# Storing the SSM states in four transfers and reordering VectorE inside the head-pair loop of a hybrid decoder step

## The chip, the cores and the metric

One Trainium2 chip, all 8 cores, each running the same program on its own share of the tokens. The metric is the device time of the slowest core, in microseconds (us). The cores do not talk to each other while the program runs. The engines of a core are called PE (TensorE, matrix products), VectorE (DVE in rows), ScalarE (ACT), GpSimd (POOL) and SyncE (SP, which only issues loads). A row that names "PEld" is TensorE loading its stationary operand.

## The reference

A decoder trunk of two layers takes one step over a prompt of 512 tokens and 8 samples of 8 tokens each, in float32. Layer 0 is half a SwiGLU, a Mamba-2 mixer, half a SwiGLU; layer 1 is half a SwiGLU, windowed attention, half a SwiGLU. The change lies in the mixer, whose 32 heads of 64 dimensions have a state of 128 numbers per dimension:

```python
z, xbc, dt_raw = split(h @ w_in)
xc = silu(conv_b + sum(xin[:, k:k + L] * conv_w[k] for k in range(4)))   # causal conv over x, B, C
xs, bm, cm = split(xc)
# h_t = exp(dt_t a) h_{t-1} + dt_t B_t x_t^T,   y_t = C_t h_t            # chunked scan, state h is an output
y = (y + d_skip * xs) * silu(z)
y = y * rsqrt(mean(y * y over a group of 512) + eps) * gate_norm
out = y @ w_out
```

The final states `h` and the last three rows ahead of the conv are outputs too.

## The kernel before, in words

Every engine has its own program, written out by hand, and the programs wait for each other only on semaphores. Within one engine the order of the code is the order of execution, so an instruction that waits holds everything behind it.

**Weights.** They come as 512 KB units of 128 x 1024 numbers, in the order of use. SyncE loads a unit into a slot of `wraw` (three slots until the mixer's heads are done, seven more after that, when `y_step` has reached its last count); ScalarE rounds it (`split_hi`, L858, into `whi`); the rest (`wlo`) is the difference, made by VectorE (`split_lo`, L1239) or, for the units of the mixer's loop, by GpSimd in two halves of 512 columns (L1702). PE multiplies with both. `whi` and `wlo` have four buffers each.

**The mixer.** After dt, B and C, a loop runs over 16 pairs of heads, p = 0 to 15. While pair p is scanned, pair p + 1 is projected. The programs of one turn, in order:

- PE: first half of x's projection for p + 1; `turn_x(p)` (L582, five transposes of x); the second half; `states(p)` (L595, which waits for the products `xdd` and `xdt`); z's projection for p + 1 (L486, L487); `outputs(p)` (L612 to L618, which wait for the state `hst` of `chain(p)`).
- VectorE: `conv_in(p+1)` (L1315 to L1320); `chain(p)` (L1403, L1408); `later_taps` (three L1325 on `cacc`); `evict_z(p+1)` (L1433, L1435, into `yall`); `conv_gate` (L1334, L1336, into `xs`); `end_states(p)` (four L1415); for some pairs `keep_group_sum` (L1443) and `low_y` (two L1448); `weighted(p+1)` (five L1380); `masked_decays` (L1394, L1395); `gated(p)` (L1421, L1422, L1424, L1427); `z_gate(p+1)` (L1439).
- ScalarE: `hst` (L1058); the conv's first tap (L910); `exponentials` ; `z_side` (L991, which copies half of z out of PSUM); `conv_act` (L917, tanh of `cacc` into `th`); `z_act` (L995, tanh of z, after `evict_z`); `split_hi` for two units (L858); `high_y` for some pairs; `square(p)`.
- GpSimd: `load_rows` (a DMA); `keep_rows`; `add_square`; `normed_y` for some pairs; `split_lo` for two units, which is four halves of L1702.

`low_y` falls in pairs 6, 7, 10, 11, 14 and 15, `keep_group_sum` in 4, 8 and 12, `normed_y` in 5, 6, 9, 10, 13 and 14. After the loop the output projection (16 units, "out") runs. GpSimd issues two stores there, on its own DMA queue: the conv's rows and the states `hends`, 2 MB in one transfer; both count on `mixer_stored`, which later stages wait for.

Of the kernel before, what the change touches and what calls it, by code (L numbers as in the profile page):

```python
# [141 lines left out]
NSPLIT = 4  # L142
# [62 lines left out]
def build(nc, w, x_in, params, consts, att_consts, dt_params, dt_mask, conv_state, ssm_state_t, cache_kt, cache_v, cache_head,  # L205
          cache_kv, final_gain, y_out, ssm_out, conv_out, kv_out, kv_kept_out, cum_rows):
    with ExitStack() as ctx:
# [640 lines left out]
        def _(act):  # L848
# [170 lines left out]
            def mixer():  # L1019
                act.wait_ge(norm_sum, NORM["dt"] + 1)  # L1020
                act.activation(rstd[:], bank[NORM_BANK], ACT.Ln, scale=1.0 / D_MODEL, bias=eps[:]).then_inc(log_ready, 1)
                act.wait_ge(log_ready, 1)
                act.activation(rstd[:], rstd[:], ACT.Exp, scale=-0.5).then_inc(rstd_ready, 1)
                split_hi(PLAN["dt"] + NSPLIT)
                act.wait_ge(conv_prm, 1)
                for c in range(2 * GROUPS):
                    i0 = 0 if c < GROUPS else LATE
                    split_hi(PLAN["b"] + c + NSPLIT)
                    if c == 4:
                        keep_dt()  # L1030
                    first_tap(c, NX + c, TILE["b"] + c, i0)
                    if c == 0:
                        softplus(0)
                    if c == 1:
                        softplus(1)
                    conv_act(c, i0)
                keep_cumulated()
                n, m = PLAN["xz"], TILE["xz"]
                keep_b(0)
                split_hi(n + NSPLIT)  # L1040
                keep_b(1)
                first_tap(conv_of(0), 0, m)
                keep_b(2)
                exponentials(0)
                z_side(0)
                conv_act(conv_of(0))
                split_hi(n + 1 + NSPLIT)
                z_act(0)
                keep_b(3)
                for p in range(NX):  # L1050
                    more, nx = p < NX - 1, 2 * p + 2
                    if not more:
                        split_hi(PLAN["out"] + NSPLIT)
                        split_hi(PLAN["out"] + NSPLIT + 1)
                    act.wait_ge(s_ready, p + 1)
                    if p:
                        act.wait_ge(ssd_done, p)
                    act.activation(hst[:, 0, :], bank[5][:, 0:P], ACT.Copy).then_inc(first_state, 1)  # L1058
                    if more:
                        first_tap(conv_of(p + 1), p + 1, m + nx)  # L1060
                    if p == NX - 2:
                        split_hi(n + nx + NSPLIT)
                    if more:
                        exponentials(p + 1)
                        z_side(p + 1)
                        conv_act(conv_of(p + 1))
                        z_act(p + 1)
                        if p < NX - 2:
                            split_hi(n + nx + NSPLIT)
                        split_hi(n + nx + 1 + NSPLIT)  # L1070
                    else:
                        split_hi(PLAN["out"] + NSPLIT + 2)
                    if p in GROUP_NORMS:
                        group_rms(GROUP_NORMS.index(p))
                    high_y(normed_tiles(p))
                    square(p)
                split_hi(PLAN["out"] + NSPLIT + 3)
                group_rms(GROUPS - 1)
                split_hi(PLAN["out"] + NSPLIT + 4)
                high_y(range(NX - 4, NX))  # L1080
# [134 lines left out]
            residual("down0", 3, G_MIX, 0)  # L1215
            mixer()
            residual("out", 2, G_FFN2, LATE)
            act.wait_ge(mixer_stored, 32)
            gate_up("gu1", 1, LATE, hBhi)
            residual("down1", 3, G_KV, LATE)  # L1220
            key_value()
# [11 lines left out]
        def _(dve):  # L1233
# [217 lines left out]
            def mixer():  # L1451
# [41 lines left out]
                for p in range(NX):  # L1493
                    more, nx = p < NX - 1, 2 * p + 2
                    if more:
                        dve.wait_ge(units_done, n + nx + 1)
                        conv_in(conv_of(p + 1), p + 1, m + nx)
                    if not more:
                        split_lo(PLAN["out"] + NSPLIT)
                    chain(p)  # L1500
                    if more:
                        later_taps(conv_of(p + 1), p + 1)
                        evict_z(p + 1)
                        if p:
                            dve.wait_ge(x_turned, p)
                        conv_gate(conv_of(p + 1), xs[(p + 1) % 2])
                    dve.wait_ge(ssd_done, p + 1)
                    end_states(p)
                    if p in GROUP_NORMS:
                        keep_group_sum(GROUP_NORMS.index(p))  # L1510
                    low_y(normed_tiles(p - 1))
                    if more:
                        weighted(p + 1)
                        masked_decays(p + 1, (p + 1) // 4)
                    gated(p)
                    if more:
                        z_gate(p + 1)
# [156 lines left out]
            residual("down0", 3, G_MIX, XSPLIT["dt"], 0, 0.5)  # L1674
            mixer()
            residual("out", 2, G_FFN2, XSPLIT["gu1"], LATE, 1.0)
            dve.wait_ge(mixer_stored, 32)
            gate_up("gu1", 1, LATE, hBlo, hBhi)
            residual("down1", 3, G_KV, XSPLIT["kv"], LATE, 0.5)
            key_value()  # L1680
# [15 lines left out]
        def _(pool):  # L1696
# [62 lines left out]
            def normed_y(tiles):  # L1759
                for t in tiles:  # L1760
                    g = t // 4
                    pool.wait_ge(grstd, g + 1)
                    pool.tensor_tensor(yall[:, t, :], yall[:, t, :], gsum[:, g, :], ALU.mult).then_inc(yn_ready, 1)

            def mixer():

                pool.wait_ge(units_done, PLAN["dt"])
# [19 lines left out]
                for p in range(NX):  # L1787
                    more, nx = p < NX - 1, 2 * p + 2
                    if p + 2 < NX:
                        load_rows(p + 2)  # L1790
                    if more:
                        keep_rows(conv_of(p + 1), p + 1, TILE["xz"] + nx)
                    if p:
                        add_square(p - 1)
                    normed_y(normed_tiles(p))
                    if more:
                        for u in range(2):
                            split_lo(PLAN["xz"] + nx + u + NSPLIT)
# [1 line left out]
                add_square(NX - 1)  # L1800
                pool.wait_ge(conv_saved, NCONV)
                pool.dma_start(conv_out, crows[:]).then_inc(mixer_stored, 16)
                pool.wait_ge(h_step, 7 * NX)
                pool.dma_start(ssm_out, hends[:]).then_inc(mixer_stored, 16)

            def attention_inputs():
                pool.wait_ge(mixer_stored, 32)
                pool.wait_ge(units_done, PLAN["gu1"])
                pool.dma_start(attc[:], att_consts).then_inc(att_loaded, 16)
                pool.dma_start(Kcache[:], cache_kt).then_inc(att_loaded, 16)  # L1810
                pool.dma_start(VT[:, 2, :], cache_v).then_inc(att_loaded, 16)
                pool.dma_start(Chead[:], cache_head).then_inc(att_loaded, 16)
# [18 lines left out]
            pool.wait_ge(gain_loaded, 16)  # L1831
            pool.wait_ge(cache_moved, 16)
            pool.wait_ge(kv_stored, 16)
            pool.wait_ge(mixer_stored, 32)


def units(w):
# [196 lines left out]
```

## Time and profile before

| | before |
|---|---|
| median of 3 runs | 1111.22 us (1110.26 to 1112.52) |
| the profiled execution, its own time | 1113.23 us |
| its span on the slowest core (core 2) | 1111.4 us |
| spans of the 8 cores | 1102.6 to 1111.4 us |
| mean granted TensorE clock of the cores | 0.973 to 0.981 |
| PE busy | 1059.4 us (95%) |
| VectorE, ScalarE, GpSimd busy | 798.1, 604.9, 208.7 us |

The times are of one profiled execution, as the hardware profiler saw it on core 2, counted from the span's start. A row of a timeline names the start, the duration, the engine, the source line and the operation with its output and inputs; "x4" means that four instructions were merged, and square brackets tell how long the engine stood idle just before and what released it. An instruction's duration holds the time in which it could not proceed after it had been started. The loop over the pairs lies between about 446 and 652 us.

### The profile page before, as it was taken

Reading aid. Unit: us, or ns where it says so; the run is one execution under the profiler, and the core shown is the slowest. Engines: PE = TensorE matmul, PEld = TensorE weight load, DVE = VectorE, ACT = ScalarE, POOL = GpSimd, SP = SyncE. Lnnn points to the kernel's source line nnn. Section 1 sums busy time; section 2 is a strip of 40 time slices with the busy share of each in tenths; the row PEclk is TensorE's granted clock in tenths of the full one; section 3 lists DMA queues with packets and bytes.
Section 4 is the critical chain, followed back from the end, with each engine's and each line's share of the span. In section 5 each row is a group of like instructions: output and inputs, shape, how many; then the busy total and the mean of one; then the engine's idle time right before and its main releaser. Section 6 shows DMA issues by size and latency. Waiting matters only on the chain.

```text
span 1111.4 us, 15470 instructions; the slowest of 8 cores (1102.6 to 1111.4 us)
## 1 busy us (share of the span) xinstructions
PE 1059.4 (95%) x5681; PEld 870.5 (78%) x5681; DVE 798.1 (72%) x1353; ACT 604.9 (54%) x1006; POOL 208.7 (19%) x226
## 2 busy tenths in 40 slices
PE   5999999999999998899999989999999999798997
PEld 3888888888888787788887789999998676475664
DVE  5644444443334488799999977988778899868996
ACT  5423232222212355556575755776557887758885
POOL 1000000000112221256554644222221000000000
PEclk9999999999999998999999999999999999859999
DMA  7433333333233354334454478998686999969990
GB/s 224 130 98 95 95 95 95 95 93 98 90 95 100 93 149 123 88 92 105 102 107 97 93 211 255 332 321 259 209 247 174 324 320 334 325 209 275 329 319 16
DMA packets 53267, 192.02 MB, mean 173 GB/s; under 512 B 6208, under 2 KB 6368, under 8 KB 52920
## 3 DMA queue, kind: packets, MB, share of 16 engines
q1 hardware_dynamic: 51000, 181.20, 52.8%
q0 software_dynamic: 1904, 9.35, 5.0%
q8 instruction: 45, 0.74, 0.3%
q10 hardware_dynamic: 288, 0.49, 0.1%
q14 instruction: 30, 0.25, 0.1%
HBM read 188.37 MB, written 3.13 MB: 172 GB/s over the span
## 4 chain that ended last, share of the span: by engine, by line
PE 76%; DVE 11%; DMA 5%; ACT 4%; issue 3%; SPq 1%; DVEq 0%; ACTq 0%
PE psum L468 37%; PE psum L705 17%; PE psum L486 12%; PE psum L487 5%; DMA wraw<-w 3%; DVE cacc L1325 2%; DVE wlo L1239 2%; ACT whi L858 1%; DMA x<-x_in 1%; PE psum L595 1%; PE psum L811 1%; PE psum L582 1%; DVE yd L1424 1%; DVE yhl L1448 1%; DVE xdd L1380 1%
## 5 line engine op out<-in xcount | busy, mean ns | idle before, releaser
L858 ACT ACTIVATE whi<-wraw 128x1024 fp32r<-128x1024 f32 (+1 forms) x345 | 357.6, 1046 | 308.4 <-PE psum L468 240.6
L1239 DVE TENSOR_TENSOR wlo<-wraw,whi 128x1024 fp32r<-128x1024 f32 (+1 forms) x314 | 382.7, 1232 | 109.9 <-ACT whi L858 107.0
L468 PE MATMUL psum<-xhl,whi 128*128 128x512 f32 (+1 forms) x1104 | 342.0, 393 | 15.8 <-DVE xhl L1245 12.4
L468 PEld LDWEIGHTS psum<-xhl,whi 128*128 128x128 f32 x1104 | 205.6, 191 | 59.2 <-issue 14.3
L468 PE MATMUL psum<-xhl,wlo 128*128 128x512 f32 (+1 forms) x552 | 214.2, 388 | 0.0
L468 PEld LDWEIGHTS psum<-xhl,wlo 128*128 128x128 f32 x552 | 105.8, 192 | 21.2
L486 PE MATMUL psum<-xhl_late,whi 128*128 128x400 f32 x352 | 104.0, 365 | 0.0
L1702 POOL TENSOR_TENSOR wlo<-wraw,whi 128x512 fp32r<-128x512 f32 x62 | 81.6, 1345 | 67.2 <-ACT whi L858 67.2
L487 PE MATMUL psum<-xhl_late,wlo 128*128 128x200 f32 x352 | 89.7, 255 | 0.0
L705 PE MATMUL psum<-whi,xchi 128*72 128x512 f32 (+1 forms) x208 | 79.1, 380 | 4.2 <-DVE xclo L1562 3.9
L705 PE MATMUL psum<-wlo,xchi 128*72 128x512 f32 (+1 forms) x208 | 78.3, 376 | 0.0
L705 PE MATMUL psum<-whi,xclo 128*72 128x512 f32 (+1 forms) x208 | 78.2, 376 | 0.0
L468 PE MATMUL psum<-hAhi,whi 128*128 128x512 f32 x176 | 69.6, 395 | 0.0
L468 PE MATMUL psum<-hAlo,whi 128*128 128x512 f32 x176 | 69.6, 395 | 0.0
L468 PE MATMUL psum<-hAhi,wlo 128*128 128x512 f32 x176 | 69.6, 395 | 0.0
L487 PEld LDWEIGHTS psum<-xhl_late,wlo 128*128 128x128 f32 x352 | 67.3, 191 | 0.0
L486 PEld LDWEIGHTS psum<-xhl_late,whi 128*128 128x128 f32 x352 | 66.2, 188 | 0.2 <-DVE xhl_late L1245 0.2
L1325 DVE SCALAR_TENSOR_TENSOR cacc<-cbuf,prm,cacc 128x521 f32<-128x521 f32 (+1 forms) x72 | 56.7, 787 | 5.5 <-ACT cacc L910 3.2
L1267 DVE TENSOR_TENSOR up<-psum,rstd 128x512 f32<-128x512 f32 x22 | 15.2, 691 | 61.9 <-PE psum L468 61.7
L486 PE MATMUL psum<-hBhl,whi 128*128 128x400 f32 x176 | 51.8, 364 | 0.0
L1714 POOL TENSOR_TENSOR sqsum<-x 128x512 f32<-128x512 f32 x1 | 1.0, 1032 | 253.0 <-DVE x L1299 253.0
L1267 DVE TENSOR_TENSOR silu<-psum,rstd 128x512 f32<-128x512 f32 x22 | 15.2, 691 | 44.3 <-PE psum L468 44.3
(276 smaller groups left out, 1779.8 us busy)
## 6 DMA issues: line engine op xcount, KB each, us to landing
wraw<-w SPq DMA_DIRECT2D x329, 512.0 KB, 8.4
wraw<-w SPq DMA_DIRECT2D x16, 384.0 KB, 3.6
A<-cum_rows POOLq DMA_DIRECT2D x16, 200.0 KB, 6.6
x<-x_in SPq DMA_DIRECT2D x8, 256.0 KB, 9.7
hends<-ssm_state_t POOLq DMA_DIRECT2D x1, 2048.0 KB, 14.5
ssm<-hends POOLq DMA_DIRECT2D x1, 2048.0 KB, 17.1
kv_kept<-cache_kv POOLq DMA_DIRECT2D x1, 480.0 KB, 4.7
cst<-consts ACTq DMA_DIRECT2D x1, 370.5 KB, 6.9
```

The costliest lines, as they stand in the source:

```text
L468: done = pe.matmul(tile_of(m, c0, c1), wt[s][:, k * P:(k + 1) * P], rhs[r](UNIT * a + k, c0, c1), start=first and k == 0 and i == 0, stop= ...
L486: pe.matmul(wide(m, 0, 2), whi[s][:, k * P:(k + 1) * P], rhs[:, :, UNIT * a + k, own], start=first and k == 0, stop=False)
L487: done = pe.matmul(wide(m), wlo[s][:, k * P:(k + 1) * P], rhs[:, 0, UNIT * a + k, own], start=False, stop=last and k == WIDTH[n] - 1)
L582: done = pe.transpose(out, xs[p % 2][:, c:c + length], ident)
L595: pe.matmul(bank[5][:, 0:P], Btm[rows, g, i, :], xdd[rows, i, :], start=i == FAR_TILES[0], stop=i == FAR_TILES[-1])
L705: done = pe.matmul(bank[bank_of][0:NO, 0:cols], src[m][:, k, :], wt[s][:, kk * cols:(kk + 1) * cols], start=k == 0 and j == 0, stop=k == k ...
L811: done = pe.matmul(bank[5][rows, 0:NO], VT[0:b - a, (0, 2, 1)[t], v], PT[j % 2][0:b - a, 2 * h + t if t < 2 else 4 + h, :], start=t == 0, ...
L858: act.activation(whi[n % NSPLIT][:, cols], wraw[SLOT[n]][:, cols], ACT.Copy).then_inc(weights_hi, 1)
L1239: dve.tensor_tensor(wlo[n % NSPLIT][:, cols], wraw[SLOT[n]][:, cols], whi[n % NSPLIT][:, cols].bitcast(F32), ALU.subtract).then_inc(weight ...
L1267: dve.tensor_tensor(out[:, c0:T], acc, rstd[:, c0:T], ALU.mult).then_inc(side_added if f else evicted, 1)
L1325: dve.scalar_tensor_tensor(cacc[ci % 2][:, i0:CLEN], cbuf[ci % 2][:, i0 + tap:CLEN + tap], prm[:, G_CONVW + CONV * c + tap:G_CONVW + CONV ...
L1702: done = pool.tensor_tensor(wlo[n % NSPLIT][:, cols], wraw[SLOT[n]][:, cols], whi[n % NSPLIT][:, cols].bitcast(F32), ALU.subtract)
```

## The change

Three things move; no arithmetic changes.

1. The states are stored in four transfers of four pairs each (512 KB) instead of one of 2 MB. Three of them are issued by GpSimd inside the loop, in pairs 5, 9 and 13, between `add_square` and `normed_y`; the last stands where the whole stood. The waits on `mixer_stored` count five transfers.
2. VectorE's order inside a pair: `conv_gate` now stands ahead of `evict_z`, and `low_y` behind `masked_decays`.
3. Around the last pair: VectorE runs `chain(15)` ahead of a weight split, and ScalarE the state copy `hst` ahead of one of two weight splits.

```diff
@@ ScalarE, mixer()
                     if not more:
                         split_hi(PLAN["out"] + NSPLIT)
-                        split_hi(PLAN["out"] + NSPLIT + 1)
                     act.wait_ge(s_ready, p + 1)
...
                     else:
+                        split_hi(PLAN["out"] + NSPLIT + 1)
                         split_hi(PLAN["out"] + NSPLIT + 2)
@@ VectorE, mixer()
+                    chain(p)
                     if not more:
                         split_lo(PLAN["out"] + NSPLIT)
-                    chain(p)
                     if more:
                         later_taps(conv_of(p + 1), p + 1)
-                        evict_z(p + 1)
                         if p:
                             dve.wait_ge(x_turned, p)
                         conv_gate(conv_of(p + 1), xs[(p + 1) % 2])
+                        evict_z(p + 1)
                     dve.wait_ge(ssd_done, p + 1)
                     end_states(p)
                     if p in GROUP_NORMS:
                         keep_group_sum(GROUP_NORMS.index(p))
-                    low_y(normed_tiles(p - 1))
                     if more:
                         weighted(p + 1)
                         masked_decays(p + 1, (p + 1) // 4)
+                    low_y(normed_tiles(p - 1))
                     gated(p)
@@ GpSimd
+            def store_states(g):
+                pool.wait_ge(h_step, 7 * 4 * (g + 1))
+                pool.dma_start(ssm_out[:, :, 4 * g:4 * g + 4, :], hends[:, :, 4 * g:4 * g + 4, :]).then_inc(mixer_stored, 16)
...
                     if p:
                         add_square(p - 1)
+                    if p % 4 == 1 and p > 1:
+                        store_states(p // 4 - 1)
                     normed_y(normed_tiles(p))
...
-                pool.wait_ge(h_step, 7 * NX)
-                pool.dma_start(ssm_out, hends[:]).then_inc(mixer_stored, 16)
+                store_states(GROUPS - 1)
```

VectorE in a pair without `low_y` (here pair 0; `yall` is z, `xs` is x after its conv, `hends` are the end states, `xdd` are products of x):

```order
 L1408 SCALAR_TENSOR_TENSOR hends<-hst,cst,hends 128x128
 L1325 SCALAR_TENSOR_TENSOR cacc_78<-cbuf_76,prm,cacc_78 128x521 x3
-L1433 TENSOR_TENSOR yall<-psum,thz 128x200
-L1435 SCALAR_TENSOR_TENSOR yall<-yall,rstd 128x200
 L1334 SCALAR_TENSOR_TENSOR xs_81<-th,cacc_78 128x440
 L1334 SCALAR_TENSOR_TENSOR xs_81<-th,cacc_78 128x56
 L1336 SCALAR_TENSOR_TENSOR xs_81<-th,cacc_78 128x2x8
+L1433 TENSOR_TENSOR yall<-psum,thz 128x200
+L1435 SCALAR_TENSOR_TENSOR yall<-yall,rstd 128x200
 L1415 SCALAR_TENSOR_TENSOR hends<-hends,decay_105,psum 128x64 x4
```

The two instructions on z moved behind the three on x; they stand directly ahead of the end states now.

VectorE in a pair with `low_y` (pair 6), from the masked decays on (`E` are the decays, `yhl` the split halves of y, `yd` and `yo` parts of y):

```order
 L1394 TENSOR_TENSOR E_88<-psum,cbm 128x2x128
 L1395 TENSOR_TENSOR E_88<-psum,cbm 72x2x72
+L1448 SCALAR_TENSOR_TENSOR yhl<-yall,prm,yhl 128x200 x2
 L1421 SCALAR_TENSOR_TENSOR yd<-xs_80,prm,psum 128x200
 L1422 TENSOR_TENSOR yo<-psum,E_89 128x200
```

The two L1448 stood ahead of the products L1380; they are now behind the decays and ahead of `gated`.

ScalarE around the last pair (`ysquare` is the square of pair 14, `whi` the rounded weights of "out"):

```order
 L1001 ACTIVATE ysquare<-yall 128x200
 L858 ACTIVATE whi_55<-wraw_53 128x1024
-L858 ACTIVATE whi_56<-wraw_51 128x1024
-L1058 ACTIVATE hst<-psum 128x128
+L1057 ACTIVATE hst<-psum 128x128
+L858 ACTIVATE whi_56<-wraw_51 128x1024
 L858 ACTIVATE whi_57<-wraw_52 128x1024
 L1001 ACTIVATE ysquare<-yall 128x200
```

The copy of the state went ahead of one of the splits.

## Rows read from the trace of the kernel before

**Rows 1.** Busy time by engine in the loop's stretch.

```profile
core 2: us, PE busy (x) PEld busy (x) DVE busy (x) ACT busy (x) POOL busy (x), PEclk, DMA share, GB/s
...
450.00:650.00 200.00, 189.89 (x1171) 164.59 (x1170) 181.30 (x494) 120.81 (x283) 108.60 (x117) 0.99 0.45 99
```

**Rows 2.** Timeline, PE: two successive transposes of x.

```profile
461.53 0.71 PE L582 MATMUL psum<-cst,xs 128*128 128x128 f32 x5
...
473.16 0.71 PE L582 MATMUL psum<-cst,xs 128*128 128x128 f32 x5
```

**Rows 3.** Timeline, VectorE: the first and last of 15 tap groups, pairs 0 and 14.

```profile
456.29 2.36 DVE L1325 SCALAR_TENSOR_TENSOR cacc<-cbuf,prm,cacc 128x521 f32<-128x521 f32 x3
...
631.70 3.84 DVE L1325 SCALAR_TENSOR_TENSOR cacc<-cbuf,prm,cacc 128x521 f32<-128x521 f32 x3
```

**Rows 4.** Timeline, VectorE: one pair (p = 2) from taps to taps.

```profile
480.77 2.35 DVE L1325 SCALAR_TENSOR_TENSOR cacc<-cbuf,prm,cacc 128x521 f32<-128x521 f32 x3
483.49 0.37 DVE L1433 TENSOR_TENSOR yall<-psum,thz 128x200 f32<-128x200 f32 x1 [0.36 <-ACT thz L991]
483.89 0.37 DVE L1435 SCALAR_TENSOR_TENSOR yall<-yall,rstd 128x200 f32<-128x200 f32 x1
484.17 0.73 DVE L1334 SCALAR_TENSOR_TENSOR xs<-th,cacc 128x440 f32<-128x440 f32 x2
...
484.91 0.85 DVE L1415 SCALAR_TENSOR_TENSOR hends<-hends,decay,psum 128x64 f32<-128x64 f32 x4
486.01 0.94 DVE L1380 TENSOR_TENSOR xdd<-psum,wsd 128x384 f32<-128x384 f32 x3 [0.25 <-PE psum L582]
...
488.54 1.17 DVE L1424 TENSOR_TENSOR yd<-yd,yo 128x200 f32<-128x200 f32 x1
489.73 1.32 DVE L1427 TENSOR_TENSOR yall<-yd,yall 128x200 f32<-128x200 f32 x1
490.98 0.35 DVE L1439 SCALAR_TENSOR_TENSOR yall<-thz,yall 128x200 f32<-128x200 f32 x1
...
493.04 2.36 DVE L1325 SCALAR_TENSOR_TENSOR cacc<-cbuf,prm,cacc 128x521 f32<-128x521 f32 x3
```

**Rows 5.** Timeline, ScalarE: the same pair.

```profile
483.05 0.34 ACT L991 ACTIVATE thz<-psum 128x200 f32<-128x200 f32 x1
483.41 0.64 ACT L917 ACTIVATE th<-cacc 128x521 f32<-128x521 f32 x1
...
484.57 1.99 ACT L858 ACTIVATE whi<-wraw 128x1024 fp32r<-128x1024 f32 x2
```

**Rows 6.** Timeline, GpSimd: the same pair's four split halves.

```profile
485.69 5.14 POOL L1702 TENSOR_TENSOR wlo<-wraw,whi 128x512 fp32r<-128x512 f32 x4 [4.99 <-ACT whi L858]
```

**Rows 7.** Two lines in the loop: count: min/median/max ns, first and last start.

```profile
L1424 DVE TENSOR_TENSOR yd<-yd,yo x15: 366/1117/1437, 464.8 to 642.6; 128x200 f32<-128x200 f32 x15
...
L1439 DVE SCALAR_TENSOR_TENSOR yall<-thz,yall x16: 352/356/366, 448.1 to 643.2; 128x200 f32<-128x200 f32 x16
```

**Rows 8.** Timelines, VectorE and PE: low_y in pair 6, PE's waits in pairs 7, 15.

```profile
535.22 2.69 DVE L1448 SCALAR_TENSOR_TENSOR yhl<-yall,prm,yhl 128x200 fp32r<-128x200 f32 x2
...
539.22 1.13 PE L595 MATMUL psum<-xdd,Btm 128*128 128x128 f32 x6 [1.10 <-DVE xdt L1380]
...
637.69 0.77 PE L582 MATMUL psum<-cst,xs 128*128 128x128 f32 x5 [1.75 <-DVE xs L1336]
```

**Rows 9.** Timeline, PE: the outputs of the last pair.

```profile
647.31 0.46 PE L612 MATMUL psum<-CT,hst 128*128 128x128 f32 x2 [1.56 <-issue]
```

**Rows 10.** After the loop: DMA issues (KB each, us to landing), timelines, a window.

```profile
ssm<-hends POOLq DMA_DIRECT2D x1, 2048.0 KB, 17.1
...
671.23 1.06 ACT L858 ACTIVATE whi<-wraw 128x1024 fp32r<-128x1024 f32 x1 [6.51 <-DMA wraw<-w]
...
673.69 0.42 PE L486 MATMUL psum<-yhl,whi 128*128 128x400 f32 x1 [1.88 <-DVE wlo L1239]
...
674.00:678.00 4.00, 4.00 (x19) 3.98 (x18) 3.97 (x7) 2.69 (x4) 3.26 (x4) 0.57 0.98 310
```

More of the change, by code:

```diff
@@ L1217, in _ @@
             residual("out", 2, G_FFN2, LATE)
-            act.wait_ge(mixer_stored, 32)
+            act.wait_ge(mixer_stored, 16 * (GROUPS + 1))
             gate_up("gu1", 1, LATE, hBhi)
@@ L1676, in _ @@
             residual("out", 2, G_FFN2, XSPLIT["gu1"], LATE, 1.0)
-            dve.wait_ge(mixer_stored, 32)
+            dve.wait_ge(mixer_stored, 16 * (GROUPS + 1))
             gate_up("gu1", 1, LATE, hBlo, hBhi)
@@ L1802, in mixer @@
                 pool.dma_start(conv_out, crows[:]).then_inc(mixer_stored, 16)
-                pool.wait_ge(h_step, 7 * NX)
-                pool.dma_start(ssm_out, hends[:]).then_inc(mixer_stored, 16)
+                store_states(GROUPS - 1)
             def attention_inputs():
-                pool.wait_ge(mixer_stored, 32)
+                pool.wait_ge(mixer_stored, 16 * (GROUPS + 1))
                 pool.wait_ge(units_done, PLAN["gu1"])
@@ L1833, in _ @@
             pool.wait_ge(kv_stored, 16)
-            pool.wait_ge(mixer_stored, 32)
+            pool.wait_ge(mixer_stored, 16 * (GROUPS + 1))
 def units(w):
```

## The prediction, made before the changed kernel was run

> **What bounds the kernel now.** Four views, in this order. The busy times by stretch say that PE is the bound of the loop over the head pairs: 189.89 of 200 us busy, VectorE 181.30 [rows 1]. PE's timeline says how fast it could be: where nothing holds it, one transpose of x follows the other after 11.63 us [rows 2]. VectorE's timeline says how fast the loop is: from the first to the last of 15 tap groups 456.29 to 631.70, 175.41 us for 14 pairs, or 12.53 each [rows 3], and 12.27 in a plain pair, without `low_y` and group work [rows 4]. So PE is filled to 95% and still follows somebody else. The fourth view is that pair on VectorE, ScalarE and GpSimd, laid beside each other; the reader is to see one ring in it. I count from the start of the taps, 480.77 = T.
>
> - z's two instructions end at T+3.49 (483.89 + 0.37) [rows 4].
> - Behind z, ScalarE does z's tanh and then rounds two weight units, from 484.57 on [rows 5]; GpSimd starts its four halves at 485.69, T+4.92, which is 1.43 after z's end, and ends at T+10.06 [rows 6]. A half is 5.14 / 4 = 1.285 us.
> - `gated`'s last two instructions, L1424 and L1427, take 1.17 and 1.32 us [rows 4]; unhindered, 0.366 was seen for L1424 [rows 7]. They end at 489.71 and 491.05, which is 0.16 and 0.22 after the ends of GpSimd's third and fourth half (489.55, 490.83). Both read two tensors from SBUF; VectorE's work on PSUM operands just before runs through the halves at its usual pace. So such an instruction waits until the half in progress is over, and one gets through per half.
> - L1439 comes 0.15 after GpSimd's last end, and the next taps 2.06 after L1439's start [rows 4].
>
> 3.49 + 1.43 + 5.14 + 0.15 + 2.06 = 12.27: the ring explains the whole pair. It runs z, ScalarE, GpSimd, VectorE, taps. Everything that makes z later makes the pair longer; PE has 0.64 us to spare.
>
> **The change part by part.** *x ahead of z.* x's `conv_gate` needs the tanh, which ScalarE does behind its copy of z: L917 runs from T+2.64 to T+3.28 [rows 5]. With 0.10 from engine to engine (L991 ends 483.39, L1433 starts 483.49 [rows 4, 5]), x can start at T+3.38; it started at T+3.40 before. So x gains nothing: z was done in a time in which VectorE had to wait for the tanh anyway. z now starts only after x's 0.74 and takes its 0.77: it ends at 3.38 + 0.74 + 0.77 = T+4.89, 1.40 later. VectorE stands idle from the end of the taps (T+2.35) to T+3.38 instead of 0.36 us.
>
> What the ring does with that: GpSimd starts at 4.89 + 1.43 = T+6.32, and its halves end at 7.60, 8.89, 10.17 and 11.46. VectorE starts the end states at about T+4.82, the products 0.8 later, and comes to L1424 2.53 behind these (486.01 to 488.54): T+8.15, in the second half. So L1424 ends at 9.05 and L1427, held by the third, at 10.39. Now L1439 is next, which also reads two tensors from SBUF (`thz`, `yall`). The rows never show it held (352 to 366 ns [rows 7]), but it never came while GpSimd was splitting. I take it as held like its two neighbours, to 11.46, ending at 11.70; the taps follow 1.71 after its end (491.33 to 493.04): T+13.41, say 13.45, since GpSimd loses a little to the third instruction in between. The lower bound is no hold: L1439 ends at 10.72 and the pair takes 12.45.
>
> The Trainium skill, page "SBUF — State Buffer", section "Who interferes with whom", states that a VectorE instruction with two SBUF inputs and a GpSimd instruction that reads SBUF exclude each other, and that whichever is issued second waits for the whole of the first. The row of L1439 taken alone gives a pair of 12.45 us, and that rule gives 13.45; the held L1424 and L1427 agree with it, and no run yet shows L1439 held.
>
> *`low_y` behind the decays.* Before, its two instructions were held in the first halves (2.69 us for two) ahead of the products, and PE waited 1.10 us for these in pair 7 [rows 8]. Now the products come first, and that wait goes. But the two still cost one half each, so L1424 and L1427 fall into the third and fourth half; L1439 is free. Pairs 7 and 11: about 13.85. Pairs 6 and 10, where GpSimd's `normed_y` also holds the taps (two SBUF tensors too; pair 14, with a split beside them, shows 3.84 for 2.35 [rows 3, 4], and I estimate a quarter of that, 0.35): 14.2. Pairs 5, 9 and 13 (`normed_y` alone; about half of it reaches the tanh): 13.6. Pairs 4, 8 and 12: the group sum and the transposes behind it delay the products by an estimated 1.2, L1424 falls into the third half, L1427 is held by the fourth to 11.68, L1439 is free and ends at 12.0: 13.7.
>
> *Sum of the loop*, T of pair 0 to T of pair 14: 4 x 13.45 + 3 x 13.7 + 3 x 13.6 + 2 x 14.2 + 2 x 13.85 = 191.8 against 175.41: **+16.4 us**. The PE waits that go (1.10 us at the products) are inside this; PE simply waits for `chain` instead.
>
> *Around the last pair.* ScalarE splits two units, 1.99 us [rows 5], ahead of the state copy, and PE waits 1.56 us ahead of its outputs [rows 9]; one split less gives back at most 1.0. The last transpose waits 1.75 us for x [rows 8], of which x ahead of z returns some 0.5 there, but z, and with it the square ahead of the copy, come later. I take **-0.5**, bounds -1.5 and +0.5.
>
> *The stores.* The one of 2 MB took 17.1 us beside the weight loads; ScalarE waited 6.51 us for a weight unit, and PE, which had some in hand, 1.88 us [rows 10]. Afterwards the granted clock was 0.57 over 4 us, between 1.2 and 2.4 GHz: another 0.43 x 4 = 1.7. Three quarters of the store's bytes leave this stretch, and the load needs to be only 2 us earlier of 17 for PE not to wait: **-3.6**, bounds 0 (the load's own queue decides) and -3.6, since PE runs on without a wait behind it. The three issues inside the loop are hidden: GpSimd idles 4.99 us per pair ahead of its halves [rows 6]; their states are long written, so that their wait holds nothing. The last store is issued where the whole was, behind it the squares of "out". Without that cover an issue would shift the halves by its own length, which I bound by 1 us, three times. The waits on the count cost nothing as long as the last store lands before the first 17.1 us are over.
>
> Total: 16.4 - 0.5 - 3.6 = +12.3. On the profiled execution's own 1113.23 us that is 1125.5; it stands 2.0 above the median of the runs, so the median goes from 1111.22 to **1123.5 us**.
>
> **The rivals.**
> 1. *It does what it is for: faster.* x's products reach PE earlier, nothing else is longer. Then PE's waits go, at most 1.10 in three pairs and 1.75 in the last [rows 8], 5.1 in all, and with 0.5 and 3.6 the time is 1102. For it: these waits are real and PE is 95% busy. Against: 12.27 is made up without PE. It decides if GpSimd's halves stay where they were relative to the taps, or if VectorE comes to L1424 0.55 earlier, within the first half.
> 2. *L1439 is not held.* Plain pairs then take 12.45 and 5, 9 and 13 12.6; the others stay. 49.8 + 41.1 + 37.8 + 28.4 + 27.7 = 184.8, +9.4 - 4.1: 1116.5. For it: it was never held in 16 times. Against: its operands.
> 3. *The holds of L1424 and L1427 are not GpSimd's.* Then z's place is free, and only VectorE's own row of work counts: its idle time grows from 0.36 + 0.25 to about 1.03, +0.4 a pair, 5.6 in 14 pairs, less 4.1: 1112.7, no change. Against: both end with a half, to 0.2 us.
>
> On the high side: PE now idles 13.45 - 11.63 = 1.8 us a pair, about as long as the 1.88 after which the clock fell [rows 10]. A fall of that size makes PE's pair 11.63 + 1.7 = 13.35, still under 13.45; if it lasts longer, 0.3 a pair or 4 us in all come on top.
>
> **How the numbers follow.** Ring as worked out: 0.72, with its own range 1119 to 1129 (0.2 a pair either way and the bounds of the stall and the last pair). Rival 2: 0.10. Rival 3: 0.06. Rival 1: 0.12. About 0.2% (2.2 us) is what a measurement of this kernel can tell from no change. Slower 0.82, same 0.06, faster 0.12. The range goes from 1113, which takes in rival 2 and leaves out rival 1 and most of rival 3, to 1130, which takes in a lower clock.
>
> **What would show it.** In the changed trace: x's L1334 at the same distance from the taps (3.4 us) and z's end at 4.9; GpSimd's halves at 6.3; L1439 at over 1 us in plain pairs; taps 13.4 apart; PE idle over 1 us ahead of L612 in nearly every pair and no wait at L595; four stores, the last landing within some 6 us; no PE wait near 672 plus the shift. I am wrong if the taps stay 12.3 apart (then the halves did not move, or do not hold), or if the weights still come late after the loop although the store is small.

## The result and the profile after

| | before | after |
|---|---|---|
| median in the comparison | 1111.22 us (1110.26 to 1112.52, 3 runs) | 1128.03 us (1127.49 to 1131.69, 4 runs) |
| ratio, with 95% interval | | 1.0151 [1.0132, 1.0171] |
| the profiled execution, its own time | 1113.23 us | 1128.13 us |
| span on the slowest core | 1111.4 us (core 2) | 1126.4 us (core 4) |
| mean span of the 8 cores | 1107.35 us | 1123.25 us |
| loop, T of pair 0 to T of pair 14, mean of 8 cores | 175.46 us | 194.70 us (193.74 to 195.75) |
| from there to the end, mean of 8 cores | 478.5 us | 475.5 us |

The change makes the kernel 1.5% slower; 1123.5 us and a range of 1113 to 1130 were forecast. The mean span grew by 15.9 us: the loop by 19.2, the part behind it shrank by 3.0, the part ahead of it by 0.3. A kernel's "loop" and "rest" below are always these two stretches, averaged over the eight cores, from the starts of the tap groups in VectorE's timeline. The rest differs by some us from core to core in one and the same run (475.0 to 480.7 before), and its mean is 477.2 to 479.7 in the four kernels below that leave the one large store as it was, so that it tells no difference under about 1.3 us; the loop's mean tells 0.2. Medians here and below are of the executions in which no die ran at a clearly lower granted clock than in the others; one of the kernel before with 1136.02 us, and slower ones of the kernels below, are left out.

**The ring after.** VectorE's timeline of the changed kernel, core 4, pair 1, a plain pair like that of [rows 4], taps to taps:

```profile
468.56 2.36 DVE L1325 SCALAR_TENSOR_TENSOR cacc<-cbuf,prm,cacc 128x521 f32<-128x521 f32 x3
471.95 0.74 DVE L1334 SCALAR_TENSOR_TENSOR xs<-th,cacc 128x440 f32<-128x440 f32 x2 [1.03 <-ACT th L917]
...
473.09 0.37 DVE L1435 SCALAR_TENSOR_TENSOR yall<-yall,rstd 128x200 f32<-128x200 f32 x1
...
476.66 0.98 DVE L1424 TENSOR_TENSOR yd<-yd,yo 128x200 f32<-128x200 f32 x1
477.68 1.33 DVE L1427 TENSOR_TENSOR yall<-yd,yall 128x200 f32<-128x200 f32 x1
478.93 1.45 DVE L1439 SCALAR_TENSOR_TENSOR yall<-thz,yall 128x200 f32<-128x200 f32 x1
...
482.09 2.36 DVE L1325 SCALAR_TENSOR_TENSOR cacc<-cbuf,prm,cacc 128x521 f32<-128x521 f32 x3
```

The same pair on ScalarE ([rows 5]):

```profile
471.20 0.64 ACT L917 ACTIVATE th<-cacc 128x521 f32<-128x521 f32 x1
473.49 0.37 ACT L995 ACTIVATE thz<-yall 128x200 f32<-128x200 f32 x1 [1.65 <-DVE yall L1435]
473.77 1.99 ACT L858 ACTIVATE whi<-wraw 128x1024 fp32r<-128x1024 f32 x2
```

and on GpSimd ([rows 6]):

```profile
474.89 5.26 POOL L1702 TENSOR_TENSOR wlo<-wraw,whi 128x512 fp32r<-128x512 f32 x4 [6.68 <-ACT whi L858]
```

Read it with T = 468.56. x's first instruction starts at T+3.39, where it was before (T+3.40); VectorE now stands 1.03 us for the tanh instead of doing z. z ends at 473.46, T+4.90 instead of T+3.49. ScalarE, which before had z in hand by then, waits 1.65 us for it. The halves start at T+6.33 instead of T+4.92 and end at T+11.59. L1424 and L1427 each end 0.2 behind a half, now the second and the third (before, the third and the fourth); and L1439, which took 352 to 366 ns in all 16 pairs [rows 7], takes 1.45 us and ends at 480.38, 0.23 after the fourth half. The pair takes 13.53 us, and that is 4.90 + 1.43 + 5.26 + 0.23 + 1.71.

That L1439 is held is also the one place at which the Trainium skill, page "SBUF — State Buffer", section "Who interferes with whom", and the rows of the kernel before taken by themselves gave two times, 13.45 and 12.45. The trace of the changed kernel agrees with the rule: 1.45 us, over 0.23 behind the half. On which of the two waits, the starts in the trace do not always fit that rule: in pair 9 on core 2 (below) the first tap starts 0.20 us ahead of GpSimd's instruction and is the one held.

Over the whole loop, VectorE's groups on core 4 (busy us, mean ns of one):

```profile
L1427 DVE TENSOR_TENSOR yall<-yd,yall 128x200 f32<-128x200 f32 x15 | 16.1, 1071 | 0.5
...
L1439 DVE SCALAR_TENSOR_TENSOR yall<-thz,yall 128x200 f32<-128x200 f32 x16 | 12.3, 769 | 0.0
```

L1439's 16 take 6.6 us more than sixteen unhindered ones: six of them take 1.45 us, in plain pairs and in pairs 5, 9 and 13, and the others 0.37 at most, where `low_y` or the group sum come ahead of it (as forecast) or where PE was late (below).

**PE's idle time and its clock.** PE no longer waits for the products anywhere in the loop (1.10 us in [rows 8]). It waits for `chain` instead: L612 starts 0.10 us after L1408 ends, in pair 1 and in pair 2. From the view of waits, core 4, whole loop ("issue" means that the view names no releaser; us in total, times, longest):

```profile
PE psum L612 <- issue: 15.6, 11, 2.3
```

Only 8 of these 11 are over 1 us, in 15 pairs; over 1 us in nearly every pair had been forecast.

After the second of these waits PE's timeline shows what the prediction had only named as a risk:

```profile
475.98 0.39 PE L468 MATMUL psum<-xhl,wlo 128*128 128x512 f32 x1
...
482.27 0.46 PE L612 MATMUL psum<-CT,hst 128*128 128x128 f32 x2 [1.84 <-issue]
...
484.82 0.63 PE L468 MATMUL psum<-xhl,wlo 128*128 128x512 f32 x1
...
488.14 0.71 PE L582 MATMUL psum<-cst,xs 128*128 128x128 f32 x5
```

A 128x512 product that takes 0.39 us takes 0.63 for some microseconds: PE stood idle 1.84 us, and a little later the granted clock fell to 1.2 GHz (0.50 of full speed while the product of 0.63 us ran). The transpose of x then comes 6.05 us after the taps instead of 4.31, and VectorE waits 1.14 us for it. What that costs shows if one and the same pair is laid side by side on two cores, here pairs 2 and 10 (window, its length, then busy us of PE, PEld, DVE, ACT and POOL; behind these the granted clock). Core 2:

```profile
477.70:491.24 13.54, 11.87 (x73) 10.23 (x73) 12.30 (x33) 6.88 (x18) 6.54 (x7) 1.00 0.30 89
...
589.05:604.47 15.42, 14.96 (x73) 12.76 (x73) 12.06 (x34) 7.57 (x20) 8.01 (x9) 0.78 0.36 117
```

Core 0, the same pairs:

```profile
476.73:490.69 13.96, 13.78 (x66) 11.79 (x67) 9.95 (x32) 6.97 (x18) 6.28 (x7) 0.76 0.36 105
...
587.61:602.13 14.52, 13.44 (x73) 11.38 (x73) 12.67 (x34) 7.56 (x20) 8.12 (x9) 0.88 0.36 103
```

Pair 2 takes 13.54 at full clock and 13.96 at 0.76; pair 10 (the second line of each) 14.52 at 0.88 and 15.42 at 0.78, and 14.26 on the core that had it best, at 1.00. Over the eight cores, pairs with a fall are longer than the shortest of their number by 0 to 0.3 us at 0.88, by 0.4 to 0.7 at 0.76, and by 1.2 in that one case. Four pairs at full clock are 0.7 us longer too, and not by the clock. One is pair 9 on core 2, VectorE and then GpSimd:

```profile
574.50 3.63 DVE L1325 SCALAR_TENSOR_TENSOR cacc<-cbuf,prm,cacc 128x521 f32<-128x521 f32 x3
```

```profile
574.10 0.67 POOL L1767 DMA_DIRECT2D ssm<-hends  x1
574.70 1.26 POOL L1763 TENSOR_TENSOR yall<-yall,gsum 128x200 f32<-128x200 f32 x2
```

The issue of the store stands ahead of `normed_y` (L1763), which so starts 0.20 us behind the taps, and here it is the taps that are held: 3.63 us for the three, against 2.97 in pair 5 on core 4, where `normed_y` is held. If each pair is taken at its shortest over the eight cores, the loop comes to 192.85 us; the mean is 194.70. Of the 1.85 us between them, 1.4 lie in the pairs with a fall and 0.3 in those four; no run took the falls away alone.

**Behind the loop.** The stores (KB each, median us to landing), to hold against [rows 10]:

```profile
ssm<-hends POOLq DMA_DIRECT2D x4, 512.0 KB, 7.9
```

PE's timeline shows no wait for weights behind the loop any more (1.88 us before), and windows of 4 us from 684 to 700 show a granted clock of 1.00 where there was 0.57. The last of the four stores lands after 10.4 us, where some 6 had been forecast. In the last two pairs PE waits 1.85, 1.50 and 1.81 us, 5.16 in all; before it was 0.40, 1.75, 0.62, 1.56 and 0.95, 5.28 in all. In these two pairs the granted clock now falls to 1.2 GHz on all eight cores, on core 4 twice (0.51 and 0.50 in the windows from 650.80 to 654.20 and from 671.30 to 674.70); before it fell there on one.

### The profile page after: what moved, and what is told of

It reads as the page before. It is cut to its first block, busy times and chain, and to the rows that moved or that the text cites. A ratio compares the mean times of both kernels' runs of the same rounds, so it can differ in the third digit from the quotient of the medians.

```text
span 1126.4 us, 15473 instructions; the slowest of 8 cores (1119.6 to 1126.4 us)
## 1 busy us (share of the span) xinstructions
PE 1071.3 (95%) x5681; PEld 881.3 (78%) x5681; DVE 805.4 (72%) x1353; ACT 605.5 (54%) x1006; POOL 212.6 (19%) x229
## 4 chain that ended last, share of the span: by engine, by line
PE 80%; DVE 12%; ACT 4%; issue 3%; DMA 1%; SPq 0%; POOL 0%; DVEq 0%; ACTq 0%
PE psum L468 40%; PE psum L705 17%; PE psum L486 12%; PE psum L487 6%; DVE cacc L1325 2%; DVE wlo L1239 1%; ACT whi L858 1%; DVE yhl L1448 1%; DMA x<-x_in 1%; PE psum L811 1%; DVE yd L1424 1%; PE psum L582 1%; PE psum L595 1%; DVE xdd L1380 1%; DVE hends L1415 0%
## 5 line engine op out<-in xcount | busy, mean ns | idle before, releaser
L468 PE MATMUL psum<-xhl,whi 128*128 128x512 f32 (+1 forms) x1104 | 349.6, 400 | 13.4 <-DVE xhl L1245 11.2
L468 PEld LDWEIGHTS psum<-xhl,whi 128*128 128x128 f32 x1104 | 211.2, 197 | 57.7 <-issue 11.5
L468 PE MATMUL psum<-xhl,wlo 128*128 128x512 f32 (+1 forms) x552 | 217.9, 395 | 0.0
L468 PEld LDWEIGHTS psum<-xhl,wlo 128*128 128x128 f32 x552 | 108.3, 196 | 22.3
## 6 DMA issues: line engine op xcount, KB each, us to landing
hends<-ssm_state_t POOLq DMA_DIRECT2D x1, 2048.0 KB, 12.5
```

The source lines that it names most:

```text
L468: done = pe.matmul(tile_of(m, c0, c1), wt[s][:, k * P:(k + 1) * P], rhs[r](UNIT * a + k, c0, c1), start=first and k == 0 and i == 0, stop= ...
```

## The experiments

### One part at a time

Four kernels, each with one part of the change on the kernel before (1111.40 us in that comparison, loop 175.46, rest 478.5).

The four stores alone:

> The kernel before with the four stores alone. Theory (the ring z, ScalarE, GpSimd, VectorE sets the loop; a store is no part of it): the taps stay 175.4 us from first to last, the wait for weights behind the loop shrinks, 2 to 3.6 us less: 1108 to 1110. Rival (the loop pays for the transfers inside it): the taps drift apart, no gain or slower than 1112.

Measured: 1110.11 us, ratio 0.999 [0.9982, 0.9999]; loop 177.88, rest 475.5. The rest gives 3.0 us back, and the loop takes 2.4 of it: pairs 5, 9 and 13 take 13.10 us instead of 12.27. GpSimd in pair 5, core 2:

```profile
513.61 0.69 POOL L1767 DMA_DIRECT2D ssm<-hends  x1
514.21 1.27 POOL L1763 TENSOR_TENSOR yall<-yall,gsum 128x200 f32<-128x200 f32 x2
```

and VectorE there:

```profile
514.01 3.63 DVE L1325 SCALAR_TENSOR_TENSOR cacc<-cbuf,prm,cacc 128x521 f32<-128x521 f32 x3
```

The issue of the store takes GpSimd 0.69 us. It does not reach the halves, as I had said; but it stands ahead of `normed_y`, which before started 0.4 us ahead of the taps and now comes 0.2 behind their start. The three taps, which read two SBUF tensors, take 3.63 us (the first alone 2.04, which outlasts both instructions of `normed_y`) where they took 2.73 in the same pair before, the tanh of x waits 1.06 us for them, and the ring starts late.

x ahead of z alone (the other order of two calls):

```diff
-                        evict_z(p + 1)
...
                         conv_gate(conv_of(p + 1), xs[(p + 1) % 2])
+                        evict_z(p + 1)
```

> The kernel before with x's conv_gate ahead of evict_z alone. Theory (ring): this alone is the loss; plain pairs go from 12.27 to about 13.5, L1439 is held in them (over 1 us instead of 0.36), and pairs with low_y, which is still ahead of the products, lose about 0.4 more than in the changed kernel: taps 195 to 198 us from first to last, 1130 to 1133 in all. Rival (the loss is from low_y's new place or from the stores): no change, 1111 to 1113. Rival (x earlier helps PE): 1106.

Measured: 1126.72 us, ratio 1.0136 [1.0123, 1.0149]; loop 191.33, rest 477.2. Plain pairs 13.32 to 13.53, pairs 4, 8 and 12 13.66 to 13.76, 5, 9 and 13 13.64, each at its shortest core. This part alone is 15.9 of the loop's 19.2 us. The forecast of 1130 to 1133 was too high: pairs with `low_y` were to lose 0.4 more than in the changed kernel and lose 0.3 less (6 and 10 13.90 against 14.25, 7 and 11 13.58 against 13.91).

`low_y` behind the decays alone:

> The kernel before with low_y behind the masked decays alone. Theory: z is where it was, GpSimd's halves too; low_y takes the holds of the first halves off the way of the products, about 0.6 less in each of pairs 6, 7, 10, 11 and 14: 3 us less in all, 1108 to 1110, and PE's wait for products (1.10) gone. Rival (low_y's new place is what costs): slower than before, 1114 and more.

Measured: 1110.85 us, ratio 0.9995 [0.9986, 1.0004], no difference, against 3 us expected; the loop is 0.7 us shorter (174.75). VectorE in pair 6, core 2:

```profile
534.83 1.94 DVE L1448 SCALAR_TENSOR_TENSOR yhl<-yall,prm,yhl 128x200 fp32r<-128x200 f32 x2
537.40 0.72 DVE L1424 TENSOR_TENSOR yd<-yd,yo 128x200 f32<-128x200 f32 x1
538.16 0.37 DVE L1427 TENSOR_TENSOR yall<-yd,yall 128x200 f32<-128x200 f32 x1
...
540.51 2.36 DVE L1325 SCALAR_TENSOR_TENSOR cacc<-cbuf,prm,cacc 128x521 f32<-128x521 f32 x3
```

The halves run there from 532.64 to 537.90. PE's wait for the products is gone, but `low_y` now uses up the halves, L1424 and L1427 stand behind it, and the pair still ends with GpSimd: 12.91 us instead of 13.13. A wait of PE of 1.10 us that goes is worth 0.2, because PE is not what sets the pair.

The last pair alone:

> The kernel before with the reordering around the last pair alone (chain ahead of the split on VectorE, the state copy ahead of one split on ScalarE). Theory: the outputs of the last pair start at most 1.0 us earlier: 1110.5 to 1112. Rival (the units of the output projection come later for it, PE waits there): 1113 and more.

Measured: 1111.54 us, ratio 1.0005 [0.9996, 1.0015]; loop and rest unchanged.

### Is it GpSimd's start?

If z is late and the pair is long only because GpSimd waits for z, the loss must go without a touch on VectorE's order. ScalarE rounds the weights behind z's tanh merely because the code says so; the changed kernel with these the other way round:

```diff
-                        z_act(p + 1)
                         if p < NX - 2:
                             split_hi(n + nx + NSPLIT)
                         split_hi(n + nx + 1 + NSPLIT)
+                        z_act(p + 1)
```

> The changed kernel with one edit on ScalarE: both weight units are rounded before z's tanh instead of behind it, so that GpSimd's halves no longer wait for z. Ring theory: z still ends at T+4.9, but the halves start near T+4.4 (behind the first rounding, which starts at the end of x's tanh, T+3.3) and end near T+9.5; L1439 is not held and the taps follow about 11.8 us apart in plain pairs, 12.0 to 12.4 in the others: loop 168 to 172 us against 194.7, total 1102 to 1106. Rival, VectorE's wait for x's tanh and its own row of work are the loss: the pairs stay at 13.3 to 13.5, total 1127 to 1128. Second rival, PE becomes the bound: pairs cannot fall under 11.63.

Measured: 1112.31 us, ratio to the kernel before 1.0011 [1.0002, 1.002]; loop 178.6. So 16.1 of the 19.2 us go, with x still ahead of z. GpSimd in a plain pair, core 5, whose taps start at 488.32:

```profile
492.62 5.13 POOL L1702 TENSOR_TENSOR wlo<-wraw,whi 128x512 fp32r<-128x512 f32 x4 [4.37 <-ACT whi L858]
```

and VectorE:

```profile
491.71 0.74 DVE L1334 SCALAR_TENSOR_TENSOR xs<-th,cacc 128x440 f32<-128x440 f32 x2 [1.04 <-ACT th L917]
...
492.85 1.29 DVE L1435 SCALAR_TENSOR_TENSOR yall<-yall,rstd 128x200 f32<-128x200 f32 x1
...
498.30 0.36 DVE L1439 SCALAR_TENSOR_TENSOR yall<-thz,yall 128x200 f32<-128x200 f32 x1
...
500.38 2.34 DVE L1325 SCALAR_TENSOR_TENSOR cacc<-cbuf,prm,cacc 128x521 f32<-128x521 f32 x3
```

The halves start at T+4.30, L1439 is free, the pair takes 12.06. The rival, that VectorE's own wait for the tanh is the loss (1127 to 1128), is out: that wait is still there, 1.04 us. But 1102 to 1106 was missed as well. What I had overlooked: halves that start earlier hold what stands there, and that is now z's L1435 (yall, rstd), 1.29 us instead of 0.37, ahead of the end states. And in pairs 4, 8 and 12 everything behind it is late for the copy of the group sum, so that PE waits 1.99 us for it: 13.44 us, and 15.45 to 15.49 in the six cases in which the granted clock fell in that pair (0.89).

With the old order, z stands ahead of the halves and cannot be held by them. All the rest as changed:

> VectorE's old order (z ahead of x), the four stores, low_y behind the decays, the last pair as changed, and ScalarE's two roundings ahead of z's tanh. Ring theory: the halves start near T+4.4 as in the run above, half a microsecond earlier than before the change (T+4.92), so plain pairs take about 11.8 against 12.27, loop 168 to 171, rest 3.0 less: total 1101 to 1105, the same as with x ahead, because then neither order of x and z sets GpSimd's start. Rival, z's place matters by itself: this run is over 5 us faster than the run above.

Measured: 1107.01 us, ratio 0.9962 [0.995, 0.9975]; loop 171.36. Plain pairs 11.66 to 11.97, 7.2 us of loop less than with x ahead of z, 5.3 of the time. So the sentence that neither order matters once GpSimd starts early falls: with GpSimd early, x ahead of z still costs, by these rows through the hold of L1435, the late group sum and the falls of the clock behind it, of which this run has none.

The change without its first part:

> The changed kernel with x behind z again; stores, low_y and the last pair stay as changed. If the parts add up: loop 175.4 + 2.5 (stores) - 0.7 (low_y) = 177.2, rest 3.0 less than before: 1110.2, ratio 0.999. If low_y and the stores cost something together that they do not cost alone (the changed kernel's loop was 3.6 us longer than with x ahead of z alone): loop 179 to 181, total 1112 to 1114.

Measured: 1108.83 us, ratio 0.998 [0.997, 0.9989]; loop 176.94, rest 475.7. The parts add up in the loop (177.2 was expected); the time is 1.4 under the 1110.2. Everything in the change but the order of x and z is worth a gain of 0.2%.

### Is the hold of L1439 on the ring?

The changed kernel with `z_gate` behind the next pair's `chain`:

```diff
                     chain(p)
+                    if p:
+                        z_gate(p)
...
                     gated(p)
-                    if more:
-                        z_gate(p + 1)
```

> The changed kernel with z_gate moved behind the next pair's taps, so that L1439 no longer stands ahead of the taps when GpSimd's fourth half runs. If the hold of L1439 is on the ring (1.45 us instead of 0.35, and 0.35 of its own): plain pairs fall from 13.5 to about 12.1 to 12.5, loop 176 to 182, total 1110 to 1116. If the hold costs nothing, because something else ends at the same time: pairs stay at 13.2 to 13.5, total 1124 to 1128. If x's tanh waits for the longer work behind the taps, the gain is less by that 0.35.

Measured: 1127.01 us, ratio to the kernel before 1.0143 [1.0127, 1.0159]; loop 192.25. Plain pairs come down to 12.97, not to 12.1 to 12.5. GpSimd of such a pair, core 5:

```profile
471.92 5.27 POOL L1702 TENSOR_TENSOR wlo<-wraw,whi 128x512 fp32r<-128x512 f32 x4 [5.99 <-ACT whi L858]
...
477.69 0.20 POOL L1729 COPY crows<-cbuf 128x6 f32<-128x6 f32 x1
477.85 0.61 POOL L1757 TENSOR_TENSOR gsum<-gsum,ysquare 128x200 f32<-128x200 f32 x1
```

and VectorE:

```profile
476.70 0.52 DVE L1320 TENSOR_TENSOR cbuf<-cbuf,crows 128x6 f32<-128x6 f32 x1
477.13 0.46 DVE L1403 SCALAR_TENSOR_TENSOR hst<-hst,decay,psum 128x64 f32<-128x64 f32 x2
477.63 0.99 DVE L1408 SCALAR_TENSOR_TENSOR hends<-hst,cst,hends 128x128 f32<-128x128 f32 x1
478.54 0.35 DVE L1439 SCALAR_TENSOR_TENSOR yall<-thz,yall 128x200 f32<-128x200 f32 x1
```

L1439 is free, and the hold is on its successors: L1320 (`cbuf`, `crows`) ends at 477.22, with the fourth half (477.19), and L1408 (`hst`, `hends`) is held to 478.62 by the sum of squares, which ends at 478.46. From the end of the halves to the taps it is 1.63 us instead of 1.94. This is pair 1, of 13.18 us; in pairs 2 and 3 at full clock, of 12.97, the halves also start earlier, at T+6.08 instead of T+6.33, as ScalarE's tanh of x there waits 0.47 us for the taps and no longer stands behind ScalarE's own work. The expectation speaks of L1439 behind the next pair's taps; the edit has it just ahead of them, so that its own 0.35 us stay in the way, and the other place was not run. Of the 1.1 us that L1439 loses by its hold, moving it away gave back 0.3 behind the halves: the next instructions that read two SBUF tensors are held in its place. With L1439 unheld I had counted 12.45 for a pair, and by this run that was too short in the same way. The loop gains little also because pairs 4, 8 and 12 grow, and not by the clock alone: pair 4 took 14.87 on four cores at full clock (13.75 in the changed kernel at its shortest). What lengthens them stays open.

### The kernel that follows from it

GpSimd's start is what counts, and the order before the change is the better one. Three more, against 1112.51 us of the kernel before: the roundings first as the only edit; the same with the stores, the three inside the loop issued behind `normed_y`; and that with `low_y` and the last pair as changed.

```diff
-                    if p % 4 == 1 and p > 1:
-                        store_states(p // 4 - 1)
                     normed_y(normed_tiles(p))
+                    if p % 4 == 1 and p > 1:
+                        store_states(p // 4 - 1)
```

> The kernel before with one edit: ScalarE's two roundings ahead of z's tanh. If GpSimd's start sets the pair: the halves start at T+4.3 instead of T+4.92, plain pairs 11.65 to 11.8 instead of 12.27, loop 168 to 171 against 175.4, rest unchanged: 1104.5 to 1107. If PE is the bound in most pairs all the same: no change, 1111.

> The kernel before with ScalarE's roundings first and the four stores, those inside the loop behind normed_y; low_y and the last pair as before. If the parts add up: the loop of the roundings alone plus 0 to 1 us for three issues, the rest 3.0 less: 1102 to 1104.5, the fastest of all. If low_y behind the decays matters once GpSimd starts early: 1 to 2 us slower than the run with it behind the decays.

> The old order of x and z, ScalarE's roundings first, low_y and the last pair as changed, and the three stores inside the loop issued behind GpSimd's normed_y instead of ahead of it. If the store costs its time by pushing normed_y into the taps: the taps of pairs 5, 9 and 13 fall from 3.65 to about 2.9 us, these pairs from 12.7 to 11.9 to 12.3, loop 1.2 to 2.3 us under the 172.5 of the same kernel with the store ahead, total 1105 to 1106.5. If the store costs by its transfer or by the issue itself, wherever it stands: pairs stay at 12.7, total 1107.4.

| | time | ratio, 95% interval | loop | rest |
|---|---|---|---|---|
| roundings first, alone | 1107.05 us | 0.9952 [0.994, 0.9964] | 169.49 | 479.7 |
| and stores behind `normed_y` | 1103.78 us | 0.9922 [0.9909, 0.9935] | 169.50 | 477.6 |
| and `low_y`, last pair as changed | 1104.49 us | 0.9929 [0.9916, 0.9942] | 169.67 | 477.6 |

GpSimd and then VectorE of the first of these, core 2, plain pair with T = 465.02:

```profile
469.34 5.02 POOL L1702 TENSOR_TENSOR wlo<-wraw,whi 128x512 fp32r<-128x512 f32 x4 [4.67 <-ACT whi L858]
```

```profile
470.81 0.94 DVE L1380 TENSOR_TENSOR xdd<-psum,wsd 128x384 f32<-128x384 f32 x3 [0.79 <-PE psum L582]
...
473.33 1.25 DVE L1424 TENSOR_TENSOR yd<-yd,yo 128x200 f32<-128x200 f32 x1
474.62 0.37 DVE L1427 TENSOR_TENSOR yall<-yd,yall 128x200 f32<-128x200 f32 x1
```

The halves start at T+4.32; plain pairs take 11.65 to 11.97, and VectorE now waits for PE, 0.79 us at the products, while PE has no idle time over 0.15 us in them: as far as these waits tell, such pairs have gone over to PE, whose floor was 11.63 [rows 2]. In the pairs with `low_y`, 12.73 and 12.39, PE still waits 0.7 and 0.5 us for the products. Left open is the last pair of these kernels, where PE now waits 3.79 us for x (1.75 before [rows 8]) and the granted clock falls to 1.2 GHz on all eight cores. The stores behind `normed_y` cost the loop nothing (169.50 against 169.49) and give 2.1 us back behind it. GpSimd of the third, core 2, pair 5:

```profile
514.09 1.78 POOL L1763 TENSOR_TENSOR yall<-yall,gsum 128x200 f32<-128x200 f32 x2
515.82 0.71 POOL L1767 DMA_DIRECT2D ssm<-hends  x1
```

Its taps start at 514.47 and take 2.76 us; with the issue ahead they took 3.65 us and the pair 12.71. (The loop of that kernel, the one above with the old order of x and z, is 171.36, not the 172.5 that the expectation names.) So what the store costs is its place ahead of `normed_y`, not its transfer. `low_y` behind the decays is worth nothing here either: 1104.49 and 1103.78 are not told apart, their intervals overlap. These two are the fastest of all, 0.7 to 0.8% under the kernel before.

## Why the forecast came out as it did, step by step

- **The ring, right.** PE 95% busy was not the bound: its waits at the products went and the kernel lost 16 us; moving GpSimd's start alone brought 6 us of loop.
- **x ahead of z, right.** x starts at T+3.39 (3.38 forecast), z ends at T+4.90 (4.89), the halves start at T+6.33 (6.32), L1439 is held, the plain pair takes 13.53 (13.45). The three rivals fell with it: 12.45 (L1439 free), no change (holds not GpSimd's), faster. Of the signs named, PE idle over 1 us in nearly every pair missed: it was so in about half of them.
- **The other pairs, right to 0.3 us**, each at its shortest core: 4, 8 and 12 13.66 to 13.75 (13.7 forecast), 6 and 10 14.24 and 14.26 (14.2), 7 and 11 13.91 and 13.92 (13.85), and 5, 9 and 13 13.85 to 13.87 (13.6; without the stores 13.64).
- **The three issues in the loop, "hidden": failed.** I looked only at the halves that follow, not at `normed_y` between. In the old order they cost 0.8 us each, in the changed one 0.2 to 0.25 and in four pairs 0.9: in pair 5 on core 4, it is `normed_y` that is held (2.20 us for two), and the taps take 2.97 against 2.74 with x ahead of z alone; in the four, it is the taps. Which of the two engines is held when `normed_y` starts 0.20 us behind the taps differs at equal starts: with the stores alone the taps in 23 of 24 pairs, in the changed kernel in 4 of 17. What decides it is not shown.
- **The clock, under-sized.** I had said a fall would stay under the pair's 13.45. Pairs with a fall took up to 1.2 us more; about 1.4 us in all, which I had on the high side of the range and not in the sum. I had counted with a fall as long as that of [rows 10]; pairs at 0.88 cost 0 to 0.3 us, those at 0.76, where it lasted twice as long, 0.4 to 0.7.
- **`low_y`.** The PE wait went, and these pairs came out as long as forecast. But that the move costs 0.3 a pair in the changed order (14.25 against 13.90, 13.91 against 13.58) and gains 0.7 us in all in the old one was not foreseen: the expectations of the two runs had 0.4 a pair the other way and 3 us.
- **The last pair, -0.5: nothing was found.** PE's waits there only changed place (5.28 and 5.16 us).
- **The stores behind the loop, -3.6: mis-sized.** Measured -3.0 in two kernels and, against the kernel with the roundings alone, -2.1 in a third; the wait of 1.88 and the fall of the clock behind it are gone. The term was read off core 2: before, such a wait (1.4 to 2.4 us) stands on five cores and a fall behind it on four, and three have neither. And the clock now falls in the last two pairs instead.

The sum: loop 192.85 with each pair at its shortest against 191.8 forecast, of which the stores explain 0.7; falls of the clock 1.4; taps held in four pairs 0.3; 1.1 less given back behind the loop and around the last pair. All of these lie on one side: +15.9 us on the mean spans and +16.8 on medians, instead of +12.3. How much of the rest's 3.0 is the stall and how much the clock behind it was not separated, nor was it tried why a fall of one length costs one pair nothing and another 0.3 us.

## What to carry to other kernels

Before an operation is moved ahead of another on one engine, ask what the one that becomes later releases on the other engines, and follow that as a ring back to the start of the next round; the engine with the highest busy share need not be on it. If a slow engine starts late only because a third one has its work in a convenient order, change that order: here one line moved on ScalarE brought 0.5%, where one line moved on VectorE cost 1.4%. An issue of a DMA is work of the engine that issues it, and it belongs behind whatever must be out of the way early.

## What the hardware showed that was not expected

- A hold moves on. L1439 went from 0.35 to 1.45 us; with it out of the way, L1320 went from 0.15 to 0.52 and L1408 from 0.35 (0.56) to 0.99; with the halves earlier, L1435 from 0.37 to 1.29. In each case the instruction ended 0.03 to 0.25 us after a GpSimd instruction.
- GpSimd's issue of a 512 KB store took 0.66 to 0.72 us of GpSimd's own time, and 0.54 to 0.60 the issue of the smaller load in each pair.
- In the loop of the changed kernel, each fall of the granted clock to 1.2 GHz (0.63 us for a product of 0.39) came behind an idle time of PE of 1.7 to 2.3 us, but not each such idle time was followed by one: in pair 2 PE stood 1.83 to 1.89 us on all eight cores, and the clock fell on four.
- When a GpSimd instruction and a VectorE instruction with two SBUF inputs start within 0.20 us of each other, either can be the one that is held: the three taps took 3.63 us or 2.96, at the same starts to 0.01 us, on different cores of the changed kernel.
